# TensorE takes one megabyte of each k range's modulation weights, in pieces between the k tiles of the block in front of the sums

**Profiler page.** One profiled execution on the slowest core, in us unless ns is written; L12 is line 12 of the kernel. 1 busy time (PEld: TensorE's weight loads), 2 busy tenths in 40 slices (PEclk: granted clock), 3 DMA queues, 4 the chain that ended last, 5 costly groups with the idle time before them and its releaser, 6 DMA issues.

```text
span 1883.8 us, 25025 instructions
## 1 busy us (share of the span) xinstructions
PE 1809.1 (96%) x8792; PEld 1523.0 (81%) x8792; DVE 1330.8 (71%) x1903; ACT 871.8 (46%) x1005; POOL 100.5 (5%) x141
## 2 busy tenths in 40 slices
PE   2999999999999999999989989999999999999998
PEld 2777888887888888888878877888888888888886
DVE  5888687877676767687887666776667777755445
ACT  4433454335454545454434546444444444444444
POOL 0000011111111111111110000000000000000000
PEclk9989999999999999999999998999999999999999
DMA  9998677787877777877876653555555555555553
GB/s 353 387 349 300 184 259 248 258 268 234 268 241 266 255 260 253 271 245 263 288 249 212 226 176 130 184 189 190 180 195 182 187 192 179 192 190 198 194 186 110
DMA packets 247792, 432.65 MB, mean 230 GB/s; under 512 B 10308, under 2 KB 101108, under 8 KB 247088
## 3 DMA queue, kind: packets, MB, share of 16 engines
q1 hardware_dynamic: 227936, 360.77, 57.9%
q0 software_dynamic: 18688, 67.33, 9.6%
q10 hardware_dynamic: 1104, 3.70, 0.5%
HBM read 429.66 MB, written 2.10 MB: 229 GB/s over the span
## 4 chain that ended last, share of the span: by engine, by line
PE 71%; DVE 13%; DMA 11%; issue 3%; ACT 1%; SPq 1%; POOLq 0%; DVEq 0%; ACTq 0%
PE ps L823 17%; DMA ada_ring<-in_ada_w 10%; PE ps L513 9%; PE ps L826 9%; PE ps L514 9%; PE ps L515 9%; DVE w_low L1272 4%; PE ps L863 4%; PE ps L864 4%; PE ps L865 4%; DVE ada_acc L1298 3%; DVE ada_acc L1345 2%; PE ps L535 1%; DMA ada_first<-in_ada_w 1%; PE ps L603 1%
## 5 line engine op out<-in xcount | busy, mean ns | idle before, releaser
L1272 DVE TENSOR_TENSOR w_low<-stage,w_high 128x1024 fp32r<-128x1024 f32 x608 | 742.6, 1222 | 317.0 <-ACT w_high L909 300.0
L909 ACT ACTIVATE w_high<-stage 128x1024 fp32r<-128x1024 f32 x552 | 583.9, 1061 | 787.1 <-PE ps L515 412.9
L513 PE MATMUL ps<-w_high,lhs 128*128 128x512 f32 x1280 | 507.7, 397 | 1.6 <-DVE w_low L1272 1.6
L515 PE MATMUL ps<-w_high,lhs 128*128 128x512 f32 x1280 | 500.7, 391 | 0.0
L514 PE MATMUL ps<-w_low,lhs 128*128 128x512 f32 x1280 | 500.5, 391 | 0.0
L823 PE MATMUL ps<-lhs,w_high 128*128 128x512 f32 x1408 | 386.1, 396 | 2.2 <-issue 2.2
L1298 DVE SCALAR_TENSOR_TENSOR ada_acc<-ada_ring,c_act,ada_acc 128x256 f32<-128x256 f32 x480 | 230.6, 480 | 116.3 <-DMA ada_ring<-in_ada_w 112.6
L513 PEld LDWEIGHTS ps<-w_high,lhs 128*128 128x128 f32 x1280 | 242.0, 189 | 51.9 <-issue 2.4
L515 PEld LDWEIGHTS ps<-w_high,lhs 128*128 128x128 f32 x1280 | 241.5, 189 | 51.6
L514 PEld LDWEIGHTS ps<-w_low,lhs 128*128 128x128 f32 x1280 | 242.1, 189 | 48.8
L823 PEld LDWEIGHTS ps<-lhs,w_high 128*128 128x128 f32 x1408 | 241.6, 190 | 35.1 <-issue 2.5
(11 more groups left out here) (190 smaller groups left out, 1125.6 us busy)
## 6 DMA issues: line engine op xcount, KB each, us to landing
stage<-in_w_in SPq DMA_DIRECT2D x100, 1024.0 KB, 6.2
stage<-in_ffn_w_up SPq DMA_DIRECT2D x176, 512.0 KB, 4.4
ada_ring<-in_ada_w POOLq DMA_DIRECT2D x128, 512.0 KB, 6.6
stage<-in_ffn_w_down SPq DMA_DIRECT2D x44, 1024.0 KB, 5.0
ada_first<-in_ada_w SPq DMA_DIRECT2D x64, 512.0 KB, 8.7
stage<-in_w_in SPq DMA_DIRECT2D x56, 512.0 KB, 8.8
stage<-in_ret_w_o SPq DMA_DIRECT2D x16, 1024.0 KB, 5.5
stage<-in_moba_w_o SPq DMA_DIRECT2D x16, 1024.0 KB, 5.4
```

The costliest lines, as they stand in the source:

```text
L513: pe.matmul(acc, hi, w_high[:, slot, k, :], start=kt == 0, stop=False)
L515: last = pe.matmul(acc, lo, w_high[:, slot, k, :], start=False, stop=kt == KT - 1)
L909: act.activation(w_high[:, h % 4, :, :], stage[:, slot, 2 * (h % 2):2 * (h % 2) + 2, :], ACT.Copy).then_inc(high_ready, 1)
L1272: dve.tensor_tensor(w_low[:, h % 4, :, :], stage[:, slot, 2 * (h % 2):2 * (h % 2) + 2, :], w_high[:, h % 4, :, :].bitcast(F32), ALU.subtra ...
```

**Starting point.**

| | before |
|---|---|
| median of 3 runs | 1885.59 us (1885.33 to 1889.23) |
| the profiled execution: its time, its span | 1885.91 us, 1883.8 us |
| TensorE matmul busy, whole span | 1809.1 us (96%) |
| VectorE busy, whole span | 1330.8 us (71%) |
| ScalarE busy, whole span | 871.8 us (46%) |
| mean granted TensorE clock | 0.987 |
| DMA, whole span | 432.65 MB, mean 230 GB/s |

**Computes.**

```python
c_act = jax.nn.silu(c)                              # c: (1, 2048)
mod = c_act @ ada_w[l] + ada_b[l]                   # ada_w[l]: (2048, 12288)
sh1, sc1, g1, sh2, sc2, g2 = [m[:, None, :] for m in jnp.split(mod, 6, axis=-1)]
u = rms_norm(x, mix_norm_pre[l]) * (1.0 + sc1) + sh1
y = token_mixer(u, w_in[l], ret_w_o[l], moba_w_o[l], w_out[l])
x = x + (1.0 + g1) * rms_norm(y, mix_norm_post[l])
u = rms_norm(x, ffn_norm_pre[l]) * (1.0 + sc2) + sh2
y = conv_ffn(u, ffn_w_up[l], ffn_conv_w[l], ffn_conv_b[l], ffn_w_down[l])
x = x + (1.0 + g2) * rms_norm(y, ffn_norm_post[l])
```

**Change tried.** The seventh of the eight 1 MB slots of each stage (`direct_slot`) is no longer taken by VectorE. TensorE multiplies its 16 blocks of 128 x 128 directly by the fitting column of c, into the same PSUM columns into which the sums go; the sums behind it now add to them. For the stages 1 to 3 these 16 products stand in three pieces (4, 6 and 6) behind the second, third and fourth k tile of RQ0; for stage 0 they stand ahead of the first sums. VectorE has 14 steps for a stage and not 16, and the first of them moves between making shift and scale and the first left operand. At the start, 16 and 14 products of the identity with itself (`keep_warm`) stand ahead of and behind the first sums, the square root's table is loaded before the squares, the mean and the inverse root come before VectorE's first step, and VectorE scales the second half of x.

```diff
@@ -357,6 +358,26 @@
 
             return KT // ada_rows(st)
 
+        def ada_steps(st):
+
+            return KT - ada_rows(st)
+
+        def direct_slot(st):
+
+            return ada_slots(st) - 2
+
+        def ada_row(st, i):
+
+            return i if i < ada_rows(st) * direct_slot(st) else i + ada_rows(st)
+
+        def steps_through(st, slot):
+
+            return ada_steps_before(st) + ada_rows(st) * (slot + 1 if slot < direct_slot(st) else slot)
+
+        def ada_steps_before(st):
+
+            return sum(ada_steps(e) for e in range(st))
+
         def split_window(st):
 
             lo = FIRST_END[st - 1, SUM_BEHIND[st - 1]] + 4 if st else 0
...
@@ -367,7 +388,8 @@
             for st in range(STAGES - 1):
                 lo, hi = split_window(st)
                 if lo <= n < hi:
-                    return st + 1, range(KT * (n - lo) // (hi - lo), KT * (n - lo + 1) // (hi - lo))
+                    steps = ada_steps(st + 1)
+                    return st + 1, range(steps * (n - lo) // (hi - lo), steps * (n - lo + 1) // (hi - lo))
             return None, ()
 
         def prepares_before(n):
...
@@ -405,7 +427,10 @@
                 q = sum(ada_slots(i) for i in range(st)) + slot
                 if q >= 4:
                     st_, slot_ = (st, slot - 4) if slot >= 4 else (st - 1, ada_slots(st - 1) + slot - 4)
-                    sp.wait_ge(ada1_step, KT * st_ + ada_rows(st_) * (slot_ + 1))
+                    if slot_ == direct_slot(st_):
+                        sp.wait_ge(ada1_direct, st_ + 1)
+                    else:
+                        sp.wait_ge(ada1_step, steps_through(st_, slot_))
                 rows_, width = ada_rows(st), ada_width(st)
                 place = ada_first[:, q % 4, :].rearrange("p (k w n) -> p k w n", k=rows_, w=2)
                 for which in range(2):
...
@@ -435,8 +460,10 @@
                                 first_ada(0, slot)
                         st_, ops = ada_ops_behind(n)
                         for i in ops:
+                            if ada_row(st_, i) == ada_rows(st_) * (direct_slot(st_) + 1):
+                                first_ada(st_, direct_slot(st_))
                             if i % ada_rows(st_) == 0:
-                                first_ada(st_, i // ada_rows(st_))
+                                first_ada(st_, ada_row(st_, i) // ada_rows(st_))
                         n += 1
 
             def load(w, G, col):
...
@@ -565,14 +592,37 @@
                 elif i >= 4:
                     pe.wait_ge(n_added, 2 * (i - 4) + t + 1)
 
-            def sum_first(st, behind):
-
-                n_out(behind, 1)
-                pe.wait_ge(ada1_step, KT * (st + 1))
-                for i in range(4 * len(FIRST_PAIRS[st])):
+            def direct_sums(st, lo, hi):
+
+                q = sum(ada_slots(e) for e in range(st)) + direct_slot(st)
+                if lo == 0:
+                    n_out(4 * st - 1, 1)
+                    pe.wait_ge(ada1_in[q % 4], 32 * (q // 4 + 1))
+                width = 4 * len(FIRST_PAIRS[st])
+                for at in range(lo, hi):
+                    k, i = divmod(at, width)
+                    kt = ada_rows(st) * direct_slot(st) + k
+                    last = pe.matmul(ps[:, 7, i:i + 1], ada_first[:, q % 4, at * P:(at + 1) * P], c_act[:, kt:kt + 1],
+                                     start=at == 0, stop=False)
+                if hi == 16:
+                    last.then_inc(ada1_direct, 1)
+
+            def sum_first(st):
+
+                pe.wait_ge(ada1_step, ada_steps_before(st + 1))
+                width = 4 * len(FIRST_PAIRS[st])
+                for i in range(width):
                     last = pe.matmul(ps[:, 7, i:i + 1], ada_acc1[:, st % 2, i * P:(i + 1) * P], ones[:, 0:1],
-                                     start=True, stop=True)
+                                     start=False, stop=i == width - 1)
                 last.then_inc(ada1_summed, 1)
+
+
+
+
+            def keep_warm(times):
+
+                for _ in range(times):
+                    pe.matmul(ps[:, 6, 0:P], ident[:, :], ident[:, :], start=True, stop=True)
 
             def first_resident(n, st, g):
 
...
@@ -583,7 +633,10 @@
                         pe.wait_ge(cols_ready, 4)
                     for k in range(2):
                         last = multiply(2 * pair + k, FIRST_BANKS[g], (n + i) % 4, k)
-                    last.then_inc(used, 1)
+                        if k == 1:
+                            last.then_inc(used, 1)
+                        if g == SUM_BEHIND[st] and (i, k) != (0, 0):
+                            direct_sums(st + 1, (None, 0, 4, 10)[2 * i + k], (None, 4, 10, 16)[2 * i + k])
 
             def first_streamed(n, st, j, summed):
 
...
@@ -614,19 +667,21 @@
             for n in range(4):
                 last = pe.transpose(ps[:, 5, n * 88:(n + 1) * 88], conv_rows[:, n, :], ident[0:88, 0:88])
             last.then_inc(cols_turned, 1)
-            sum_first(0, -1)
+            keep_warm(16)
+            direct_sums(0, 0, 16)
+            sum_first(0)
+            keep_warm(14)
             n = 0
             for st in range(STAGES):
                 summed = st + 1
                 for g in FIRST_ORDER[st]:
                     if g < 4:
                         first_streamed(n, st, g, summed)
-                        behind = 4 * st + g
                     else:
                         first_resident(n, st, g)
                     n += len(FIRST_PAIRS[st])
                     if g == SUM_BEHIND[st]:
-                        sum_first(st + 1, behind)
+                        sum_first(st + 1)
                         summed += 1
 
             def ret_side(G):
...
@@ -939,6 +994,7 @@
             act.activation(c_act[:, :], ps[:, 4, 0:KT], ACT.Silu).then_inc(cols_ready, 1)
             act.activation(cols[:, :], ps[:, 4, 0:7 * KT], ACT.Copy).then_inc(cols_ready, 1)
             junk = src_b[:, 0:8, :].rearrange("p k n -> p (k n)")
+            load_root_table()
             for t in range(T):
                 act.wait_ge(x_in[t], 16)
                 if t:
...
@@ -1332,8 +1388,9 @@
 
             def first_ada(st, i):
 
-                slot = sum(ada_slots(e) for e in range(st)) + i // ada_rows(st)
-                k, width = i % ada_rows(st), 2 * ada_width(st)
+                row = ada_row(st, i)
+                slot = sum(ada_slots(e) for e in range(st)) + row // ada_rows(st)
+                k, width = row % ada_rows(st), 2 * ada_width(st)
                 if k == 0:
                     dve.wait_ge(ada1_in[slot % 4], 32 * (slot // 4 + 1))
                 block_, acc = ada_first[:, slot % 4, k * width:(k + 1) * width], ada_acc1[:, st % 2, 0:width]
...
@@ -1341,8 +1398,8 @@
                     wait(dve, ada1_summed, st - 1)
                     op = dve.tensor_scalar(acc, block_, c_act[:, 0:1], None, ALU.mult)
                 else:
-                    dve.wait_ge(ada1_step, KT * st + i)
-                    op = dve.scalar_tensor_tensor(out=acc, in0=block_, scalar=c_act[:, i:i + 1], in1=acc,
+                    dve.wait_ge(ada1_step, ada_steps_before(st) + i)
+                    op = dve.scalar_tensor_tensor(out=acc, in0=block_, scalar=c_act[:, row:row + 1], in1=acc,
                                                   op0=ALU.mult, op1=ALU.add)
                 op.then_inc(ada1_step, 1)
 
...
@@ -1368,24 +1425,27 @@
                     b = gate_b[:, t, j * NC:(j + 1) * NC]
                     dve.tensor_tensor(b, b, ps[:, 6 + t, :], ALU.add).then_inc(n_added, 1)
 
-            for i in range(KT):
+            dve.wait_ge(squared, 2)
+            mean_of(0, 1)
+            inverse_root(0)
+            dve.wait_ge(norm_inv, 1)
+            dve.tensor_scalar(x_sb[:, 1, :], x_sb[:, 1, :], rstd[:, 1:2], None, ALU.mult).then_inc(x_scaled, 1)
+            for i in range(ada_steps(0)):
                 first_ada(0, i)
-                if i == 3:
-                    dve.wait_ge(squared, 2)
-                    mean_of(0, 1)
-                if i == 6:
-                    inverse_root(0)
             for n in range(8 * G_FIRST):
                 st = prepares_before(n)
+                next_st, steps = ada_ops_behind(n)
                 if st is not None:
                     first_shift_scale(st)
+                    if st and steps:
+                        first_ada(next_st, steps[0])
+                        steps = steps[1:]
                     for pair in FIRST_PAIRS[st]:
                         lhs_pair(0, pair, src_b)
                 add_streamed(n)
                 low_part(n, n // 2 % 4, n)
-                st, ops = ada_ops_behind(n)
-                for i in ops:
-                    first_ada(st, i)
+                for i in steps:
+                    first_ada(next_st, i)
             add_streamed(8 * G_FIRST)
             dve.wait_ge(consts_in, 48)
             dve.wait_ge(cols_ready, 4)
```

(7 more changed lines are left out.)

**Predicted.** VectorE bounds the kernel until the last sums, TensorE behind them. 2.6 + 1.4 + 0.75 - 1 = 3.7 us at three sums, 12.9 us with the last clock term, less about 1 us for DMA: 1873 us, 8 in 10 between 1867 and 1880.

**After the run.** Run time stayed within half a per cent, down by 0.41%.

| | before | after |
|---|---|---|
| median | 1885.99 us (6 runs, 1885.33 to 1889.23) | 1879.22 us (6 runs, 1878.59 to 1880.76) |
| ratio to before | | 0.9959, 95% interval 0.9945 to 0.9973 |
| the profiled execution: its time, its span | 1885.91 us, 1883.8 us | 1878.78 us, 1877.0 us |
| TensorE matmul busy, whole span | 1809.1 us | 1830.4 us |
| VectorE busy, whole span | 1330.8 us | 1322.4 us |

The kernel became 6.8 us faster, 0.4%; the forecast was 1873 us, 12.6 us less than the 1885.59 us of the runs known then.

The account below looks back on a forecast made before the run.

Parts of the forecast that it names:

- VectorE sets the pace up to the last sums, TensorE behind them: Until the last sums, about 180 us, VectorE is the limit; TensorE has no idle time behind them, so gains stay.
- Two steps less are worth 2.6 us at each of three sums, 7.8 us: In each stage VectorE is spared two steps of 1.3 us, 2.6 us gained at each of the last three sums.
- TensorE's products take 2.1 us, and 1 us of them shows: TensorE's 16 more products take 2.1 us at full speed, mostly in time it waited; 1 us counts as cost.
- At stage 0 the products and the warming fit ahead of the last load: nothing: At stage 0 the last load sets the start, so extra products and warming ahead of it change nothing.
- With no wait left the clock holds: 1.4 us at each of three sums and 2.4 us behind the last: With hardly any wait, TensorE's clock holds: 1.4 us returned at each sum, 2.4 us in products behind the last.
- The moved first step gives 0.75 us at each sum but the last; the full DMA queues cost about 1 us: Next stage's first step fills VectorE's wait, 0.75 us, nothing behind the last sums; late slots at the first cost 1 us.
- The feared other side: TensorE waits inside RQ0 for slot or bank, clock falls, extra products add 6.4 us: 1891 us; slower given 0.03.

**Why the prediction was right in its direction and too large.**

The main cause of the measured gain is that TensorE no longer waits for VectorE at the last three sums: these waits, 10.0 us before, are gone, and the sums behind them run at full clock (1.93 us each and not about 3.5 us). In the stretch from the sums of stage 0 to the sums of stage 3 TensorE's idle time fell from 15.5 to 1.4 us, and the stretch from 142.7 to 135.0 us, although TensorE had some 10 us of direct products more to do in it.

Two parts of the change take the wait away, and their gains do not add up. With VectorE's 16 steps put back and the products left out in the stages 1 to 3, all the rest of the change in place, the stretch took 139.4 us and the kernel 1.0003 of the time before (0.9988 to 1.0017). From there two steps less on VectorE alone shortened the stretch by 7.4 us and the products alone by 2.1 us, and both together by 4.4 us. The products fill the wait rather than shorten it, and once VectorE has 14 steps they are mostly more work: they cost 3.0 us. The times agree that either part alone brings the gain: 0.9939 (0.9917 to 0.9960) with the 14 steps alone, which leaves out an eighth of shift and scale, 0.9961 (0.9943 to 0.9979) with the products alone, 0.9959 (0.9945 to 0.9973) with both.

Point by point:

- **VectorE sets the pace up to the last sums, TensorE behind them.** Right. TensorE's wait of 3.5 us at each of the last two sums and 2.9 us at the one before is gone, and what was won at the last sums (4.5 us) was still there 57.7 us later, at TensorE's first transpose of `rot` behind the stages.
- **Two steps less are worth 2.6 us at each of three sums, 7.8 us.** Too large. Without the products they were worth 7.4 us, but 1.7 us of that are sums at full clock, which the forecast counts apart; 5.7 us are left. Beside the products, which had already filled the wait, they were worth 2.3 us.
- **TensorE's products take 2.1 us, and 1 us of them shows.** The first half was wrong: a line of 16 one-column products in the profile was taken for 16 products of the program, but the sums are 8 products of two records each. The 16 direct products take 3.8 us at full clock. The second half held, by luck: without them the stretch was 3.0 us shorter, 1 us for each sum. TensorE has so become the engine that comes last, 1.7 us behind VectorE at the last sums.
- **At stage 0 the products and the warming fit ahead of the last load: nothing.** This step failed, by 3.3 us. The load of the seventh slot lands so late that TensorE waits 5.0 us for it; the clock is then at 0.50, and the direct products take 6.99 us, which ends behind VectorE's last step. With stage 0's slot put back on VectorE the sums started 1.7 us earlier, as early as before within 0.2 us. The other 1.4 us are the sums themselves, 3.55 us in place of 2.14 us. Before, the transposes of x ended 2.35 us ahead of them; the change moved these to an earlier time, but that this is the reason is not shown, as the sums took 3.57 us too when 38 warming products stood ahead in place of 16. These 38 left a wait of 1.04 us ahead of the direct products and brought back 0.5 us only.
- **With no wait left the clock holds: 1.4 us at each of three sums and 2.4 us behind the last.** Right for the sums, which returned 4.7 us together (1.93 us against 3.54, 3.54 and 3.43 us). Wrong behind the last: the granted clock still falls to 0.50 (1.2 GHz) behind two of the three sums, with TensorE busy in every microsecond. Behind the last sums it costs 1.7 us, as much as it did before, so that nothing was returned there: from there to the first transpose of rot both kernels take 57.7 us. With 512-column products in place of the one-column ones the clock stayed at 1.00 around all three sums, and that part took 56.1 us; but in the two kernels without direct products in the stages 1 to 3 it fell at all six sums, behind waits of 1.4 to 2.9 us. The Trainium skill, in "TensorE: Matmul & The Clock Gate", section "What's actually happening", has the clock depend on how busy TensorE has been recently. The profile's busy time alone does not bear that out: the granted clock went from 1.00 to 0.50 with TensorE busy for 1.00 us of every microsecond.
- **The moved first step gives 0.75 us at each sum but the last; the full DMA queues cost about 1 us.** Neither was measured alone. With 16 steps and no products, the moved step and the new start in place, the stretch was 3.3 us shorter than before, but 3.0 us of that are the sums, two of which took 2.03 and 1.95 us. That leaves 0.3 us for the moved step and all else. The first stage won only 1.2 us, with the queues at 1.05 and 386 GB/s as before; but no wait of TensorE or VectorE for a load shows after stage 0, so that the queues held it up is not shown.

The sum from the traces is +3.3 us at stage 0, -7.7 us in the stages and nothing up to rot: -4.5 us that belong to the change. The forecast's terms add up to 11.9 us (the 1873 us stated are 12.6 us less than the 1885.59 us then measured), 7.4 us too many. Of these 3.3 us are the start and 2.4 us the clock behind the last sums. The remaining 1.8 us or so lie in the stages, where the terms add up to 9.5 us and 7.7 us were measured: the sums returned 4.7 us and not 4.2 us, the products cost 3.0 us as forecast, and the two steps with the moved step and the queues brought 6.0 us and not 8.3 us. The other 2.3 us of the measured 6.8 us lie between 235 us and the end, mostly in waits for `o_ret` and `gate_a`; the latter differs as much among kernels with the same code there, so these 2.3 us stay open. The measured 1879.22 us lie only 0.8 us inside the forecast's range of 1867 to 1880 us, and without these 2.3 us they would lie outside: that part was luck.

The feared other side, a TensorE that waits inside the block RQ0 ahead of the sums for the seventh slot or for its bank of PSUM, did not come: at the last two of the three sums the waits there are 0.2 us for the addition and none for the load.

**What to carry to other kernels.**

Before work is moved to an engine that has idle time, count how many records of the profile one operation of the program makes, and see which engine comes last once the work has moved: here the wait was 3.5 us, VectorE gave up 2.6 us, and TensorE took on 3.8 us, so TensorE came last by 1.7 us. Taking work from the engine that is waited for and filling the wait of the other are two remedies for one wait, and their gains do not add: 7.4 us and 2.1 us alone, 4.4 us together. A smaller share than a whole slot for TensorE may be better, as it now reaches the sums after VectorE; this was not tried.

**What the runs showed of the hardware.**

TensorE's granted clock fell to 0.50 while its busy share was 1.00 in every microsecond around it, behind 3.8 us of one-column products and 1.9 us of sums; with products of 512 columns in 3.6 us it did not, at three sums of one profile. The fall is not certain to come: the kernels with one-column direct products had it at 7 of 12 sums. The two kernels without them had it at 6 of 6: behind waits of 1.41 to 1.53 us it came after sums at full clock (1.95 us each), and so it did twice behind waits of 2.73 and 2.85 us (sums of 2.03 and 1.95 us), while the third such wait had it ahead of the sums, which took 3.57 us. So a sum at full clock does not mean that the clock held: it can fall within the next microseconds.

A product of plain 32-bit floats shows as two records of about 0.12 us each at full clock with one column: 32 records in 3.8 us. The Trainium skill, in "FP8 and Floating Point Precision", section "TensorE Precision Notes", gives true FP32 four passes through the array; the trace has two records for each product and doesn't show what lies inside a record.
